# Gathers of cache pages on another queue, and per-head keys made for two tiles at once, in a hybrid decoder step

## The edit

The gathers are issued from GpSimd's program, in the same steps, instead of SyncE's. The latents of two tiles of the prompt are kept side by side (`ct` gets a place for each), and part 7 of every second tile makes the keys of both, with 256 moving columns instead of 128. They fill two banks of PSUM and four buffers, of which one is new (`m_kx_hi`) and one shared with another tile (`am`). Copies, low halves and stores of the keys follow in every second tile, and the waits for the stores are counted by pairs.

```diff
-        kn_hi, kn_lo = kt_hi, kt_lo
+        kx_hi = sb("m_kx_hi", [P, RH, P], F32R)
+        kn_hi, kn_lo = ([t[:].rearrange("p a b -> p (a b)").rearrange("p (a t) -> p a t", t=2 * P) for t in x]
+                        for x in ((kt_hi, kx_hi), (kt_lo, am)))
+        kn_lo[1] = kn_lo[1].bitcast(F32R)
...
-        ct_hi, ct_lo = pair("m_ct", [P, KC, P])
+        ct_hi, ct_lo = pair("m_ct", [P, KC, 2, P])
...
# SyncE
-                if 0 <= g - 8 < DEC_B * N_PAGES:
-                    gather(g - 8)
...
-                    done(sp, "knl", e)
-                    for x, src in enumerate((kn_hi, kn_lo)):
-                        for o in range(2):
-                            dst = T["KT"].rearrange("(a e) x d t -> e x d a t", e=2)[o, x, :, :, c]
-                            sp.dma_start(dst, src[64 * o:64 * o + 64].bitcast(F32)).then_inc(st_k, 16)
+                    if prompt(e) % 2:
+                        done(sp, "knl", e)
+                        both = slice(c.start - P, c.stop)
+                        for x, halves in enumerate((kn_hi, kn_lo)):
+                            for y, src in enumerate(halves):
+                                for o in range(2):
+                                    dst = T["KT"].rearrange("(y a e) x d t -> y e x d a t", y=2, e=2)[y, o, x, :, :, both]
+                                    sp.dma_start(dst, src[64 * o:64 * o + 64].bitcast(F32)).then_inc(st_k, 16)
...
# GpSimd
+            def gather(i):
+
+                if i == 0:
+                    g_.wait_ge(tabled, 16)
+                b, k = divmod(i, N_PAGES)
+                page = g_.value_load(table[0:1, i:i + 1])
+                rows = slice(k * PAGE, (k + 1) * PAGE)
+                g_.dma_start(T["LAT"][b, rows], T["lat_pool"][ds(page, 1)].rearrange("a p c -> (a p) c")).then_inc(gathered, 16)
+                g_.dma_start(T["PEK"][b, rows], T["pe_pool"][ds(page, 1)].rearrange("a p c -> (a p) c")).then_inc(gathered, 16)
...
                 each_tile(g, tile)
+                if 0 <= g - 8 < DEC_B * N_PAGES:
+                    gather(g - 8)
...
# ScalarE, part 7
-                    done(a, "kn", e)
-                    copy(kn_hi[:], grid(B0), "knh")
+                    if n % 2:
+                        done(a, "kn", e)
+                        a.activation(kn_hi[0], pairs(B0), ACT.Copy)
+                        copy(kn_hi[1], pairs(B3), "knh")
...
# VectorE, part 7
-                    done(v, "knh", e)
-                    low(kn_lo[:], grid(B0), kn_hi[:], "knl")
+                    if n % 2:
+                        done(v, "knh", e)
+                        done(v, "red", e)
+                        v.tensor_tensor(kn_lo[0], pairs(B0), kn_hi[0].bitcast(F32), ALU.subtract)
+                        low(kn_lo[1], pairs(B3), kn_hi[1], "knl")
...
# TensorE, part 7
-                    for a in range(NH // 2):
-                        for c in range(KC):
-                            i = three(p, bk[:, B0, a * P:(a + 1) * P], uk_hi[:, c, a * P:(a + 1) * P], uk_lo[:, c, a * P:(a + 1) * P],
-                                      ct_hi[:, c], ct_lo[:, c], c == 0, c == KC - 1)
-                    i.then_inc(S["kn"], 1)
+                    n = prompt(e)
+                    if n % 2:
+                        done(p, "qtl", e)
+                        for a in range(NH // 2):
+                            out = bk[:, (B0, B3)[a // 2], a % 2 * 2 * P:(a % 2 + 1) * 2 * P]
+                            f = slice(a * P, (a + 1) * P)
+                            for c in range(KC):
+                                x_hi, x_lo = (t[:, c].rearrange("p e t -> p (e t)") for t in (ct_hi, ct_lo))
+                                i = three(p, out, uk_hi[:, c, f], uk_lo[:, c, f], x_hi, x_lo, c == 0, c == KC - 1)
+                        i.then_inc(S["kn"], 1)
```

More of the change, by code:

```diff
@@ L241, in front @@
         only_prompt = "st s1 s2 sh sl ct cth ctl kn knh knl vv vvh vvl red ot o".split()
+        by_pair = "kn knh knl".split()
         def done(eng, name, e):
             n = e + 1 - (name in only_prompt and e >= SAMPLE)
+            if name in by_pair:
+                n = n // 2
             if n > 0:
@@ L337, in z_there @@
                     stored(sp, NC * (0 if e == SAMPLE else prompt(e) // PER) + c - 1 - k)
[L339 to L347, removed]
             def load_state(j):
@@ L640, in grid, with pairs @@
                 return bk[:, k, :].rearrange("p (a b) -> p a b", b=P)
+            def pairs(k):
+                return bk[:, k, :].rearrange("p (a t) -> p a t", t=2 * P)
             def tile(e, k):
@@ L668, in tile @@
                     done(a, "kt", e)
-                    if n:
-                        a.wait_ge(st_k, 64 * n)
+                    if n >= 2:
+                        a.wait_ge(st_k, 128 * (n // 2))
                     if e == SAMPLE + 1:
@@ L697, in tile @@
                     a.activation(pe_hi[:], bk[0:ROPE, B1, KL:KL + P], ACT.Copy)
-                    copy(ct_hi[:], bk[:, B1, 0:KL].rearrange("p (c t) -> p c t", c=KC), "cth")
+                    copy(ct_hi[:, :, n % 2], bk[:, B1, 0:KL].rearrange("p (c t) -> p c t", c=KC), "cth")
                 elif k == 5:
@@ L851, in grid, with pairs @@
                 return bk[:, k, :].rearrange("p (a b) -> p a b", b=P)
+            def pairs(k):
+                return bk[:, k, :].rearrange("p (a t) -> p a t", t=2 * P)
             def tile(e, k):
-                w, sample = width(e), e == SAMPLE
+                w, sample, n = width(e), e == SAMPLE, prompt(e)
                 turn = cs[0:w].rearrange("p (a b) -> p a b", a=2)
@@ L912, in tile @@
                         v.wait_ge(sums, 2)
+                    if n >= 2:
+                        v.wait_ge(st_k, 128 * (n // 2))
                     v.tensor_tensor(am[0:w, :, 0:w], grid(B0)[0:w, :, 0:w], over_heads(keep_s[:] if sample else keep[:], RH),
@@ L917, in tile @@
                     v.tensor_tensor(pe_lo[:], bk[0:ROPE, B1, KL:KL + P], pe_hi[:].bitcast(F32), ALU.subtract)
-                    low(ct_lo[:], bk[:, B1, 0:KL].rearrange("p (c t) -> p c t", c=KC), ct_hi[:], "ctl")
+                    low(ct_lo[:, :, n % 2], bk[:, B1, 0:KL].rearrange("p (c t) -> p c t", c=KC), ct_hi[:, :, n % 2], "ctl")
                 elif k == 4 and not sample:
@@ L1165, in tile @@
                 elif k == 7 and not sample:
-                    for a in range(NH // 2):
-                        for c in range(KC):
-                            i = three(p, bk[:, B0, a * P:(a + 1) * P], uk_hi[:, c, a * P:(a + 1) * P], uk_lo[:, c, a * P:(a + 1) * P],
-                                      ct_hi[:, c], ct_lo[:, c], c == 0, c == KC - 1)
-                    i.then_inc(S["kn"], 1)
+                    n = prompt(e)
[8 more added lines that the diff above has]
+                        i.then_inc(S["kn"], 1)
                     done(p, "s1", e)
                     for c in range(KC):
-                        i = three(p, bk[:, B4, :], ct_hi[:, c], ct_lo[:, c], uv_hi[:, c], uv_lo[:, c], c == 0, c == KC - 1)
+                        i = three(p, bk[:, B4, :], ct_hi[:, c, n % 2], ct_lo[:, c, n % 2], uv_hi[:, c], uv_lo[:, c], c == 0, c == KC - 1)
                     i.then_inc(S["vv"], 1)
```

## What the kernel has to compute

```python
# the keys of the prompt, per head, from the normalised latent (256 wide, 8 heads of 64)
k_nope = jnp.einsum('bsc,chn->bshn', c_kv, w_uk)
v = jnp.einsum('bsc,chv->bshv', c_kv, w_uv)
...
# the cache of the new tokens: 8 x 32 pages of 128 rows, in the order of the page table
past_lat = cache_kv_latent[l, page_table].reshape(dec_b, past_len, KV_LORA)
past_pe = cache_k_rope[l, page_table].reshape(dec_b, past_len, MLA_ROPE)
```

## Where the time went without the edit

| | |
|---|---|
| median of 3 runs | 2498.0 us (2497.95 to 2498.69) |
| profiled execution, time | 2495.97 us |
| profiled execution, span | 2494.2 us |
| TensorE (PE) busy | 2389.0 us, 96% of the span |
| VectorE (DVE) | 1396.5 us, 56% |
| ScalarE (ACT) | 1089.3 us, 44% |
| GpSimd (POOL) | 635.4 us, 25% |
| gathers of latent pages on SyncE's queue | 256 of 128 KB, median 2.6 us from issue to landing |
| gathers of rotary pages on SyncE's queue | 256 of 16 KB, median 2.4 us |

### Its profile

How to read it: one execution, slowest core, us unless ns; L and a number is a source line. 1 busy time by engine, 2 the same in 40 slices (tenths; PEclk the granted TensorE clock), 3 DMA queues, 4 the chain that set the end, 5 groups by cost and what they waited for, 6 DMA issues and landing times. The chain is left out here.

```text
span 2494.2 us, 41732 instructions
## 1 busy us (share of the span) xinstructions
PE 2389.0 (96%) x14802; PEld 2123.0 (85%) x14802; DVE 1396.5 (56%) x2551; ACT 1089.3 (44%) x2287; POOL 635.4 (25%) x532
## 2 busy tenths in 40 slices
PE   7999999999999999999997999799999998899998
PEld 7999987778878788788886889689999998789887
DVE  4435544345543455435455999778888886333342
ACT  3223432234331343323335778568888884111111
POOL 0023312124300333003321767622000011323222
PEclk9999999899999999999998999989999999999999
DMA  6678766678777787666755454264334423565651
GB/s 202 196 178 226 210 193 194 187 193 235 211 232 198 194 232 220 197 176 166 199 162 206 147 159 150 69 157 121 87 93 106 110 73 99 177 186 148 165 184 53
DMA packets 495889, 417.17 MB, mean 167 GB/s; under 512 B 56130, under 2 KB 447043, under 8 KB 488515
## 3 DMA queue, kind: packets, MB, share of 16 engines
q1 hardware_dynamic: 475186, 391.17, 56.2%
q10 hardware_dynamic: 18768, 17.04, 2.2%
q0 software_dynamic: 1728, 6.29, 0.8%
HBM read 307.65 MB, written 144.49 MB: 181 GB/s over the span
## 5 line engine op out<-in xcount | busy, mean ns | idle before, releaser
L65 PE MATMUL a_bank<-a_h_hi,a_w_hi 128*128 128x512 f32 (+1 forms) x1640 | 594.0, 362 | 17.2 <-DVE a_w_lo L825 10.0
L67 PE MATMUL a_bank<-a_h_hi,a_w_lo 128*128 128x512 f32 (+1 forms) x1640 | 581.8, 355 | 0.0
L66 PE MATMUL a_bank<-a_h_lo,a_w_hi 128*128 128x512 f32 (+1 forms) x1640 | 581.2, 354 | 0.0
L611 ACT ACTIVATE a_w_hi<-a_w_raw 128x1024 fp32r<-128x1024 f32 x168 | 175.3, 1043 | 435.0 <-PE a_bank L67 245.6
L65 PEld LDWEIGHTS a_bank<-a_h_hi,a_w_hi 128*128 128x128 f32 x1640 | 310.9, 190 | 61.6 <-DVE a_w_lo L825 16.2
L67 PEld LDWEIGHTS a_bank<-a_h_hi,a_w_lo 128*128 128x128 f32 x1640 | 310.5, 189 | 40.8
L66 PEld LDWEIGHTS a_bank<-a_h_lo,a_w_hi 128*128 128x128 f32 x1640 | 311.4, 190 | 35.5
L825 DVE TENSOR_TENSOR a_w_lo<-a_w_raw,a_w_hi 128x1024 fp32r<-128x1024 f32 x164 | 219.4, 1338 | 195.6 <-ACT a_w_hi L611 195.4
L1933 DVE TENSOR_TENSOR t_pt<-t_bank,t_pt 128x512 fp32r<-128x512 f32 (+3 forms) x320 | 188.8, 606 | 32.3 <-ACT t_pt L1871 28.7
L1885 ACT ACTIVATE t_prob<-t_bank,t_nm 128x512 f32<-128x512 f32 (+3 forms) x320 | 195.9, 624 | 14.6 <-DVE t_nm L1953 12.0
L1871 ACT ACTIVATE t_pt<-t_bank 128x512 fp32r<-128x512 f32 (+3 forms) x320 | 162.6, 539 | 33.4 <-PE t_bank L2030 27.8
(11 more groups left out here) (383 smaller groups left out, 5452.0 us busy)
## 6 DMA issues: line engine op xcount, KB each, us to landing
a_w_raw<-in_w_in SPq DMA_DIRECT2D x164, 512.0 KB, 4.5
between_zT<-a_zo SPq DMA_DIRECT2D x164, 256.0 KB, 4.1
between_LAT<-in_lat_pool SPq DMA_DIRECT2D x256, 128.0 KB, 2.6
p_lat<-between_LAT SPq DMA_DIRECT2D x64, 512.0 KB, 3.2
y_mg<-between_zT SPq DMA_DIRECT2D x112, 128.0 KB, 2.3
a_x<-in_x_prompt SPq DMA_DIRECT2D x16, 512.0 KB, 5.5
m_zt<-between_zT SPq DMA_DIRECT2D x16, 512.0 KB, 4.7
m_zs<-between_zT SPq DMA_DIRECT2D x32, 256.0 KB, 5.7
```

What stands on the lines that cost most here:

```text
L65: pe.matmul(out, lh, rh, start=start, stop=False)
L66: pe.matmul(out, lh, rl, start=False, stop=False)
L67: return pe.matmul(out, ll, rh, start=False, stop=stop)
L611: a.activation(w_hi[:, i % 2, :, 0:m], w_raw[:, i % 2, :, 0:m], ACT.Copy).then_inc(w_his, 1)
```

## Measured

New time over old: 0.9911, so faster.

| | before | after |
|---|---|---|
| median | 2498.0 us | 2477.21 us (2475.06 to 2478.32) |
| ratio to before | | 0.9911, 95% interval 0.9891 to 0.993 |
| span of the profiled execution | 2494.2 us | 2475.6 us |
| TensorE busy | 2389.0 us | 2369.3 us |
| VectorE busy | 1396.5 us | 1412.1 us |

The kernel is 20.8 us faster. All of it lies in the joint stage: the next stage's first load of cached pages is issued at 1324.9 us before and at 1302.0 us after, 22.9 us earlier, and the later stages take some 4 us more in this execution. These lines are the instructions on `p_lat`, first before, then after: duration minimum, median and maximum in ns, first and last start in us.

What follows compares the result with a forecast made beforehand. TensorE was taken to set the pace of the joint stage, busy 1189.57 of 1218 us. Sum: 2498 - 19 (products) - 2 (earlier weights) + 3 (new waits), about 2480 us, range 2470 to 2490 us.

Steps and rivals of the forecast that it cites:

- SyncE's relief: Joint stage: 512 transfers leave SyncE's queue, which TensorE hardly waits for; 0 to 4 us gained from earlier loads of weights.
- The products: Key expansion on TensorE: 24 products of 256 columns take 2.9 us against 5.26 us for two tiles; 19 us saved.
- GpSimd's share: Joint stage: issuing 512 transfers at 0.58 us each, 297 us, lifts GpSimd from 24% to about half of the stage.
- new waits: Joint stage: TensorE waits 2 to 3 us more for GpSimd's results, as GpSimd now spends time issuing transfers.
- only bunch: Copies, low halves and stores of the keys keep their total and merely gather on every second tile; no cost counted.
- A slower kernel: Gathers cost GpSimd 1.6 us instead of 0.58 us, TensorE waits for its low halves; about 2538 us; slower given 0.11.

## Review

### Why the prediction was right in time and wrong in two of its terms

The main cause of the 20.8 us (2498.0 to 2477.21 us) is in TensorE's products for the keys: 24 of them with 256 moving columns serve two tiles instead of 48 with 128, and one of twice the width takes 0.118 us to the start of the next instead of 0.11 us. That is 19.4 us by the trace (8 pairs of 2 x 2.63 - 2.83 us), and some 22 us, give or take 6, by experiment: with the products cut back to 128 columns and all the rest of the change kept, the kernel took 2499.13 us, no less than before. Beside it stand two terms of some 11 us each that cancel: SyncE's relief and the cost of the pairing. Counted by edits instead of terms the order is another: the pairing alone, its cost included, made the kernel 6.7 us faster, the move of the gathers alone 10.8 us.

- *The products were priced at 2.4 us a pair, 19 us in all.* Right: 2.43 us a pair. The price came from a run of 256-column products elsewhere in the kernel (0.12 us each) and not from the column count, by which the narrow ones would have been half as long. That columns don't set the pace here is seen in the trace: products of 8 columns, also in the joint stage before, start 0.11 us apart as well, each with a weight load of its own.

```profile
408.54 0.25 PE L67 MATMUL a_bank<-m_qk_hi,m_qt_lo 128*128 128x8 f32 x1
408.65 0.25 PE L65 MATMUL a_bank<-m_qk_hi,m_qt_hi 128*128 128x8 f32 x1
```

 The Trainium skill says, in "TensorE: Matmul & The Clock Gate", section "Back-to-back issue gap", that in a stream of weight loads and products both set the spacing; this trace agrees in so far as 8 and 128 columns cost the same, though its step at 128 columns is 110 ns where the page has about 81 ns, and the measurement decides.

- *SyncE's relief was priced at 0 to 4 us, because TensorE hardly waits for its queue (28 us idle in all) and only weights would come earlier.* This step failed. With the gathers moved alone the kernel took 2487.66 us instead of 2498.42 us, 10.8 us less. Most of it lies where the tile of the new tokens runs, and what TensorE waited for there was not weights. SyncE stores one state of the retention branch, loads a later one when the store has landed, and had two steps of gathers and a load of weights to issue before the next store: 9.4 us a round before, 7.8 us with the gathers moved. ScalarE and VectorE split the state into halves, and TensorE waits for the low one. From 420 to 480 us it was idle for only 3.0 us of 60, all for these halves, but its granted clock was 0.86, between the two levels of 2.4 and 1.2 GHz. Time at the lower level is counted as busy: in the changed kernel TensorE is listed as busy for 5.84 of the 6.8 us from 640.0 us, all of them at a granted clock of 0.50. By estimate the stretch lost 3.0 us by idling and 8.4 us by the clock, so idle time showed about a quarter of the price. What the move freed is SyncE's time: a page cost it one read of 0.27 us and two issues of 0.49 us, with the instructions between them 1.6 us a step. With 24 counts on a semaphore put in their place, 1.35 us a step, the time went back to 2502.29 us beside 2499.76 us before. There the states were late again (their stores land in 4.3 us, before in 4.5, with the gathers moved in 2.3), and so were the weights (ScalarE waits 139 us for them in the stage, before 183, with the gathers moved 95). How the 10.8 us divide between states and weights isn't shown.

- *GpSimd's share was to rise from 24% to about half, with 2 to 3 us of new waits.* The issue cost was nearly right, 0.51 and 0.49 us each where 0.58 was taken, and the share rose to 41%. But the gathers alone brought TensorE no new wait for what GpSimd makes: the one for the sums of squares, `m_csr`, whose squares come from GpSimd, stayed at 3.0 us.

- *The copies, low halves and stores were taken to "only bunch", at no cost.* This step failed too. With the pairing alone the kernel took 2491.75 us, 6.7 us less than before instead of 19; and the kernel with both parts and narrow products took 11.5 us more than the one with the gathers alone. Before, every tile had its keys, 2.63 us of TensorE; now every second tile has none, and TensorE is at the next one that much sooner, while the path over the other engines (`m_a_hi` on ScalarE, `m_a_lo` and the squares `m_csq` on GpSimd, their sums `m_csr` on VectorE) has not become shorter. TensorE's wait for `m_csr` grew from 3.0 us to 10.4 to 10.7 us in the three kernels that make the keys in pairs and take the squares in their old place. The granted clock fell behind the two longest of these waits, 3.0 us each: in the changed kernel it is 0.66 in the ten us from 640 us and again in those from 943 us, by estimate 6.8 us lost. The waits that were added, 7.6 us, and this clock make 14 us in that execution, so they are of the size of the cost. With the squares taken before `m_a_lo` the wait fell to 0.6 us, but 6.9 us of waits for `m_cg_lo`, GpSimd's next result, came instead and the time fell by only 5.9 us to 2471.35 us, within overlapping intervals; so that this one wait is the whole cost isn't shown.

- *A slower kernel, by gathers of 1.6 us each on GpSimd,* didn't come: 0.5 us each; 1.6 us is what a whole step, the read and both issues, had cost SyncE. By the Trainium skill, "DMA: Bandwidth & Descriptors", section "Issuing engine by pattern", SyncE's and ScalarE's way of issuing is generally faster than GpSimd's. The trace agrees on the transfers (latent pages 2.9 us from issue to landing instead of 2.6, rotary pages 3.3 instead of 2.4), but no engine needs the pages before the next stage, and the time of the issuing engine decided.

The sum came right by luck: the error in the relief (2 us taken, 10.8 us measured) and the error in the new waits (3 us taken for GpSimd's issuing, 11.5 us measured for the pairing) have opposite signs and about the same size. The products' 19 us were right by their reason.

### What to carry to other kernels

Price an engine that issues transfers by what stands behind them in its program: follow each wait of TensorE back to the transfer that ends it, which need not be the largest one. Look at the granted clock of each stretch beside its idle time: here 3.0 us of short waits went with some 8 us lost at the lower clock. When work of the pacing engine is bunched into every second round, the other engines have less time in the rounds without it; look at which path then ends last. To test an issuing engine's time, give the time back with instructions that stay in the program and move nothing.

### What the runs showed of the hardware that was not expected

- 512 transfers of 128 bytes from DRAM to DRAM made a 2487.66 us kernel take 2602.07 us. SyncE's queue shows 475186 packets instead of 458802, 32 more for each, and the median time of the weights from issue to landing rises from 5.6 to 6.9 us. A tiny transfer was no cheap stand-in for an issue.
- An issue from DRAM to DRAM with the page number in a register costs SyncE and GpSimd about the same here, 0.49 to 0.51 us: on SyncE 0.50 us (median) for 128 KB as for 128 bytes.
- A float32 product of 256 columns, of operands already split in halves, costs TensorE 0.118 us where one of 128 columns costs 0.11 us.
